# Modulation vectors multiplied on TensorE in four column groups instead of on VectorE

### Which function is being tuned?

```python
def ada_terms(cvec, w_mod, b_mod):
    m = jax.nn.silu(cvec) @ w_mod + b_mod          # 1024 -> 6 x 1024
    ...
def modulate(x, g, shift, scale):
    return rms_norm(x, g) * (1.0 + scale) + shift
...
    x = x + g1 * lat_out                            # lat_out: attention and gated delta rule
    x = x + g2 * conv_ffn(modulate(x, norm2_g[l], sh2, sc2), w_up[l], ...)
...
cs = jax.nn.silu(c)                                 # second block, two layers
for l in range(DEPTH_2):
    mod = cs @ ada_w[l] + ada_b[l]
    sh1, sc1, g1, sh2, sc2, g2 = jnp.split(mod, 6, axis=-1)
    ...
```

### What does the change do?

The eight row tiles of a unit are multiplied on TensorE. The stationary operand is the scalar column broadcast to 32 columns, the moving operand is the row tile, and tile k writes to partitions 32(k mod 4) to 32(k mod 4)+31 of a bank, so each column group accumulates two tiles. ScalarE copies the bank to SBUF, and two matmuls against a column that selects one row out of each 32 turn and add the four rows. This sum stands one place later in PE's order than the products of its unit. `ada` waits for it. The VectorE products are gone.

```diff
+    allc[:, 640] = i % 32 == 0
...
-        facc2 = sb("facc2", [P, 2, 2, UW])
+        mrow = sb("mrow", [P, 2, UW])
...
-            def fill_sum(rg, part, u):
-
-                pe.wait_ge(fill_ready, fills[0] + 1)
-                acc = facc2[:, fills[0] % 2, 0, :]
-                fills[0] += 1
-                bank = rg.take(pe, ("ada", part, u))
-                for j in range(2):
-                    ins = mm(bank[:, j:j + 1], acc[:, j * P:(j + 1) * P], ones[:, 0:1], start=True, stop=True)
-                    if j == 0:
...
+            def mod_rows(rg, part, u):
+
+                w = unit(("mod", part, u)).rearrange("p (k n) -> p k n", k=KT)
+                if part:
+                    pe.wait_ge(cs_ready, 2)
+                bank = rows_of[part, u] = rg.take(pe, ("ada", part, u))
+                for k in range(KT):
+                    g = k % 4
+                    c = cs[:, k, 0:1] if part == 0 else cs2[:, k:k + 1]
+                    ins = mm(bank[32 * g:32 * g + 32, 0:UW], c.to_broadcast([P, 32]), w[:, k, :], start=k < 4, stop=k >= 4)
+                    if k == 0:
                         pay(ins)
                 owe()
                 rg.done(("ada", part, u), ins)
+
+            def mod_sum(part, u):
+
+                mods[0] += 1
+                pe.wait_ge(mrow_ready, mods[0])
+                bank = rows_of[part, u]
+                for j in range(2):
+                    ins = mm(bank[:, UW + j:UW + j + 1], mrow[:, (mods[0] - 1) % 2, j * P:(j + 1) * P], c_all("pick", 1),
+                             start=True, stop=True)
+                    if j == 0:
+                        pay(ins)
+                ins.then_inc(mod_summed, 1)
...
+            def mod_place(n):
+                if n:
+                    mod_sum(0, 7 + n)
+                if n < 16:
+                    mod_rows(C, 0, 8 + n)
...
                     if f < FT:
                         up(f)
+                    if f >= 2:
+                        mod_sum(part, f - 2)
                     if f:
-                        fill_sum(A, part, f - 1)
+                        mod_rows(A, part, f - 1)
...
+            def mod_copy(rg, part, u):
+
+                bank = rg.full(act, ("ada", part, u))
+                if mods[0] >= 2:
+                    act.wait_ge(mod_summed, mods[0] - 1)
+                F(mrow[:, mods[0] % 2, :], bank[:, 0:UW], ACT.Copy).then_inc(mrow_ready, 1)
+                mods[0] += 1
...
-            def fill(part, u):
...
-                for i in range(KT):
-                    acc = facc2[:, n % 2, i % 2, :]
-                    c = cs[:, i, 0:1] if part == 0 else cs2[:, i:i + 1]
-                    if i < 2:
-                        ins = V.tensor_scalar(acc, w[:, i, :], c, None, ALU.mult)
-                    else:
-                        dve.wait_ge(dve_step, steps[0] - 1)
-                        ins = V.scalar_tensor_tensor(out=acc, in0=w[:, i, :], scalar=c, in1=acc, op0=ALU.mult, op1=ALU.add)
...
             def fill_place(n):
-                if n < 16:
-                    fill(0, 8 + n)
                 if n >= 1:
                     ada(0, 7 + n)
...
-                if f < 24:
-                    fill(1, f)
-                if f:
-                    ada(1, f - 1)
+                if f >= 2:
+                    ada(1, f - 2)
```

More of the change, by code:

```diff
@@ L39 @@
 NARROW = 128
-C_ALL = dict(ident=0, ones=128, ustrict=256, iota=384)
-C_ALL_W = 640
+C_ALL = dict(ident=0, ones=128, ustrict=256, iota=384, pick=640)
+C_ALL_W = 641
 C_ONE = dict(ones64=0, rot64=128, sel=256, u_fwd=512, u_bwd=640, strict_fwd=768, strict_bwd=896,
@@ L327, in build @@
         dve_step, act_step, pool_step = sem("dve_step"), sem("act_step"), sem("pool_step")
-        fill_ready = sem("fill_ready")
+        mrow_ready, mod_summed = sem("mrow_ready"), sem("mod_summed")
         cs_ready, sq_ready, root_ready, norm_out = sem("cs_ready"), sem("sq_ready"), sem("root_ready"), sem("norm_out")
@@ L543, in ada_rows @@
                 A.done(("ada", 0, u), ins)
-            fills = [0]
-            def fill_sum(rg, part, u):
-                pe.wait_ge(fill_ready, fills[0] + 1)
-                acc = facc2[:, fills[0] % 2, 0, :]
-                fills[0] += 1
-                bank = rg.take(pe, ("ada", part, u))
-                for j in range(2):
-                    ins = mm(bank[:, j:j + 1], acc[:, j * P:(j + 1) * P], ones[:, 0:1], start=True, stop=True)
-                    if j == 0:
+            mods = [0]
+            rows_of = {}
+            def mod_rows(rg, part, u):
[8 more added lines that the diff above has]
+                    if k == 0:
                         pay(ins)
@@ L866, in advance @@
                         A.done(("st", g), ins)
+            def mod_place(n):
[3 more added lines that the diff above has]
+                    mod_rows(C, 0, 8 + n)
             for what, *args in DELTA:
                 dict(prepare=prepare, level=level, advance=advance,
-                     fill=lambda n: n and fill_sum(C, 0, 7 + n))[what](*args)
+                     fill=mod_place)[what](*args)
             def head_norm_sum(j):
@@ L942, in ffn @@
                         down(f - 2)
+                mod_sum(part, 23)
             norm_sum(3)
@@ L1521, in _ @@
                     advance(*args)
+                elif what == "fill" and args[0] < 16:
+                    mod_copy(C, 0, 8 + args[0])
             def last_og():
@@ L1542, in _ @@
                     F(y, y, ACT.Silu).then_inc(silu_ready, 1)
+                    mod_copy(A, 1, f - 1)
+            mod_copy(A, 1, FT)
+            mod_copy(A, 1, FT + 1)
             norm(4)
@@ L1586, in _ @@
                         F(yc[:, f % 3, 0:T], bank[:, 0:T], ACT.Silu).then_inc(silu_ready, 1)
+                        if f:
+                            mod_copy(A, 2, f - 1)
+                    mod_copy(A, 2, FT - 1)
+                    mod_copy(A, 2, FT)
+                    mod_copy(A, 2, FT + 1)
             for tt in range(TT):
@@ L1754, in ada @@
                 bank = rg.full(dve, n)
+                mods[0] += 1
+                dve.wait_ge(mod_summed, mods[0])
                 c = slice(2 * u, 2 * u + 2)
                 if part == 0:
-                    ins = V.tensor_tensor(m1[:, c, 0], bank[:, 0:2], v(0, V_BMOD + 2 * u, 2), ALU.add)
+                    ins = V.tensor_tensor(m1[:, c, 0], bank[:, UW:UW + 2], v(0, V_BMOD + 2 * u, 2), ALU.add)
                 else:
-                    ins = V.tensor_tensor(m2[:, part - 1, c], bank[:, 0:2], v(3, V_BADA + 48 * (part - 1) + 2 * u, 2), ALU.add)
+                    ins = V.tensor_tensor(m2[:, part - 1, c], bank[:, UW:UW + 2], v(3, V_BADA + 48 * (part - 1) + 2 * u, 2), ALU.add)
                 rg.free(n, ins)
@@ L2048, in _ @@
                     V.tensor_tensor(gT[:, (f - 1) % 4, :], y[:, 0:T], y[:, T:512], ALU.mult).then_inc(gT_ready, 1)
-                if f < 24:
-                    fill(1, f)
-                if f:
-                    ada(1, f - 1)
+                if f >= 2:
+                    ada(1, f - 2)
+            ada(1, 23)
             residual(acc_jobs("ffn1"), m1[:, 40:48, 0])
@@ L2083, in _ @@
                             A.free(n, V.tensor_tensor(gT[:, f % 4, :], yc[:, f % 3, 0:T], bank[:, T:512], ALU.mult))
[L2084 to L2087, removed]
+                        if f >= 2:
+                            ada(2, f - 2)
+                    ada(2, 23)
                     residual(acc_jobs("ffn2"), m2[:, 0, 40:48])
```

### What does the profiler show before the change?

The page is one execution under the profiler, slowest core; times in us unless marked ns, Lnnn a source line. Parts: engine busy times, 40 slices in busy tenths (PEclk is TensorE's granted clock), DMA queues, the critical chain, the costliest instruction groups (busy, mean ns, idle before and its releaser), DMA issues.

```text
span 2404.7 us, 27505 instructions
## 1 busy us (share of the span) xinstructions
PE 2168.5 (90%) x10648; PEld 1795.8 (75%) x10648; DVE 1388.8 (58%) x2276; ACT 902.0 (38%) x1321; POOL 83.6 (3%) x104
## 2 busy tenths in 40 slices
PE   7899578877999989879999996799989999999997
PEld 4646377776888867568887865688878778887886
DVE  0432558673545531334335033598979889898887
ACT  3222412001111122310001122486867767686774
POOL 0000040420000000000000000000000000000000
PEclk9999689888999999999999998699999999999999
DMA  9312002123777743227777302298989989899993
GB/s 317 102 53 67 4 1 71 53 88 105 268 241 257 243 148 123 70 85 254 240 245 245 123 1 96 80 357 310 375 273 366 324 315 352 300 376 306 356 320 135
DMA packets 313710, 483.57 MB, mean 201 GB/s; under 512 B 14461, under 2 KB 202318, under 8 KB 313294
## 3 DMA queue, kind: packets, MB, share of 16 engines
q1 hardware_dynamic: 309920, 478.52, 57.6%
q10 hardware_dynamic: 3630, 2.90, 0.4%
HBM read 480.33 MB, written 1.05 MB: 200 GB/s over the span
## 4 chain that ended last, share of the span: by engine, by line
PE 83%; DVE 10%; ACT 3%; issue 2%; POOL 2%; DMA 0%; DVEq 0%; SPq 0%; ACTq 0%
PE bank L583 14%; PE bank L901 13%; PE bank L1073 10%; PE bank L1075 10%; PE bank L1074 10%; PE bank L922 6%; PE bank L967 2%; PE bank L573 2%; PE bank L817 2%; DVE facc L1741 2%; PE bank L822 2%; PE bank L629 1%; PE bank L647 1%; PE bank L1095 1%; PE bank L539 1%
## 5 line engine op out<-in xcount | busy, mean ns | idle before, releaser
L2148 DVE TENSOR_TENSOR ring_parts<-ring,ring_parts 128x1024 fp32r<-128x1024 f32 x480 | 583.2, 1224 | 100.5 <-ACT ring_parts L1609 64.3
L1609 ACT ACTIVATE ring_parts<-ring 128x1024 fp32r<-128x1024 f32 x480 | 508.7, 1061 | 191.8 <-PE bank L1075 191.4
L583 PE MATMUL bank<-arena,ring 128*128 128x256 f32 (+1 forms) x1360 | 346.7, 414 | 42.9 <-DVE arena L2019 31.4
L583 PEld LDWEIGHTS bank<-arena,ring 128*128 128x128 f32 x1360 | 263.2, 196 | 117.2 <-issue 50.2
L901 PE MATMUL bank<-arena,ring 128*128 128x256 f32 x1408 | 315.6, 383 | 6.8 <-ACT arena L1309 6.8
L1073 PE MATMUL bank<-ring_parts,xg_parts 128*128 128x512 f32 (+1 forms) x768 | 295.6, 385 | 25.9 <-DVE ring_parts L2148 18.2
L901 PEld LDWEIGHTS bank<-arena,ring 128*128 128x128 f32 x1408 | 267.7, 192 | 43.5 <-issue 7.6
L1075 PE MATMUL bank<-ring_parts,xg_parts 128*128 128x512 f32 (+1 forms) x768 | 290.0, 378 | 6.7 <-issue 6.7
L1074 PE MATMUL bank<-ring_parts,xg_parts 128*128 128x512 f32 (+1 forms) x768 | 289.0, 376 | 0.0
L1073 PEld LDWEIGHTS bank<-ring_parts,xg_parts 128*128 128x128 f32 x768 | 147.1, 192 | 53.0 <-issue 24.8
L1075 PEld LDWEIGHTS bank<-ring_parts,xg_parts 128*128 128x128 f32 x768 | 146.8, 191 | 33.7 <-issue 7.6
(11 more groups left out here) (300 smaller groups left out, 2596.9 us busy)
## 6 DMA issues: line engine op xcount, KB each, us to landing
ring<-in_moe_w_up_dram SPq DMA_DIRECT2D x176, 512.0 KB, 5.7
ring<-in_moe_w_gate_dram SPq DMA_DIRECT2D x152, 512.0 KB, 5.4
ring<-in_moe_w_down_dram SPq DMA_DIRECT2D x152, 512.0 KB, 5.6
ring<-in_ada_w_dram SPq DMA_DIRECT2D x48, 1024.0 KB, 5.2
ring<-in_w_in_dram SPq DMA_DIRECT2D x39, 1024.0 KB, 5.1
ring<-in_w_mod_dram SPq DMA_DIRECT2D x24, 1024.0 KB, 5.3
ring<-in_w_up_dram SPq DMA_DIRECT2D x22, 1024.0 KB, 5.1
ring<-in_w_out_dram SPq DMA_DIRECT2D x12, 1024.0 KB, 4.8
```

What stands on the lines that cost most here:

```text
L583: ins = mm(bank[:, 0:width], w[:, k, j * P:(j + 1) * P], h[:, k, 0:width], start=k == 0, stop=k == KT - 1)
L1609: F(wH[n % AHEAD], raw[n % HALVES], ACT.Copy).then_inc(wh_ready, 1)
L2148: V.tensor_tensor(wL[n % AHEAD], raw[n % HALVES], wH[n % AHEAD], ALU.subtract).then_inc(wl_ready, 1)
```

### How long did it take before?

| | us |
|---|---|
| median of 3 executions | 2401.86 (2396.8 to 2406.36) |
| profiled execution, its time | 2406.54 |
| its span | 2404.7 |
| PE busy | 2168.5 (90%) |
| VectorE busy | 1388.8 (58%) |
| ScalarE busy | 902.0 (38%) |
| products on VectorE in the fills, lines 1738 and 1741 together | 384 + 128 instructions, 157.6 for line 1741 |
| granted TensorE clock, mean | 0.947 of full |

### What did the forecast say?

The prediction took PE's instruction stream as the limit in the dense feed-forwards, where 48 units add 2.0 us each, with the delta stage near zero: 2402 + 96 + 2 = 2500 us, range 2430 to 2600 us.

### What happened to the run time?

Slower: a run takes 2.2% more time than it did.

| | before | after |
|---|---|---|
| median of 4 executions, us | 2401.15 | 2459.38 (2458.5 to 2461.57) |
| ratio to before, 95% interval | | 1.0225 (1.0198 to 1.0251) |
| span of the profiled execution, us | 2404.7 | 2457.6 |
| PE busy, us | 2168.5 | 2232.1 |
| VectorE busy, us | 1388.8 | 1181.0 |

What follows compares the result with a forecast made beforehand.

Steps and rivals of the forecast that it cites:

- VectorE works beside PE in the feed-forwards, so taking its products away there shortens nothing: Dense feed-forwards, 48 units: PE's instruction stream is the limit with no idle time, so removing VectorE's products saves nothing.
- Serial, a unit adds 3.5 us: Feed-forward units: 16 added records run one after another at 0.218 us each, 3.5 us a unit.
- the forecast's upper case: Whole kernel: fully serial products would give near 2595 us.
- The second record of a product waits for the first on its own group, and only the next group's first record runs beside it: 2.0 us a unit, 96 us: Feed-forward units on PE: nine steps of 0.218 us, 2.0 us a unit, 96 us for 48 units.
- The case that the forecast called full overlap: Feed-forward units: all four column groups run side by side, 0.9 us a unit, near 2435 us.
- In a level of the delta stage, 3.4 us of VectorE work hides behind PE, and only 0.9 us of it is paid: Delta stage level: PE waits only 0.88 us, so hidden 3.4 us of VectorE work buys 0.9 us.
- The delta stage nets near zero: Delta stage, 16 units: about 13 us lost in levels, 10 to 15 us given back where levels are over.
- The copies on ScalarE are hidden: ScalarE's added copies: claimed to be hidden.
- The strongest way to the other side: Full overlap adds 43 us, delta stage gives back 56 us: 2389 us; chance of faster by over 0.5% 0.04.

### Why the direction was right and the size of one term was not

The main cause of the 2.25% is that 48 of the 64 moved units stand in the two dense feed-forwards, where PE hardly ever waits, and each adds 1.09 us to PE there: 1.00 us for its products, 0.07 us for a longer sum and 0.02 us for a longer up-projection behind it. 48 x 1.09 = 52 us, and the measured ratio of 1.0225 is 54 us. With only these 48 units moved the kernel took 2456.35 us, ratio 1.0222 (1.0205 to 1.024), so the other 16 add nothing that can be measured. The forecast was 2500 us, in a range of 2430 to 2600 us; 2459 us was measured, so the forecast was 41 us too high, and one term was 44 us too large.

- "VectorE works beside PE in the feed-forwards, so taking its products away there shortens nothing": right but for the end of the first feed-forward. With six of eight VectorE products left out in these stages, the stretch of the second feed-forward's up-projections stayed at 222.90 us to the hundredth. The changed kernel has 244.35 us there, 21.45 us more for 20 units and one sum fewer. But at 846 us in the kernel before PE waited 2.76 us for VectorE's products and ran the next 32 records at a granted clock of 0.81; without the products the first feed-forward was 4.6 us shorter. The stretch behind it was 4.3 us longer, at a granted clock of 0.93 instead of 0.95, with the products left out as in the changed kernel, so in the sum nothing was won.
- "Serial, a unit adds 3.5 us": right as a bound. With the scalar broadcast to all 128 columns and no column groups, a unit held PE for 3.54 us and the kernel took 2606.70 us in one execution; the forecast's upper case was 2595 us.
- "The second record of a product waits for the first on its own group, and only the next group's first record runs beside it: 2.0 us a unit, 96 us": this step failed. It took PE for one queue that stops at the first record that must wait. The records of a unit start in four rounds of four, 216 ns apart, the records of a round 7 ns apart, and a unit takes 1.00 us. With tiles of the same group made neighbours in the order, where that rule asks for 2.8 us, a unit took 1.02 us. With the products of a unit done twice it took 1.86 us, so the price is 0.216 us a round and 0.13 us fixed. The term was 48 x 2.0 = 96 us and is 48 x 1.09 = 52 us. The case that the forecast called full overlap (2435 us, with 0.9 us a unit) had the right mechanism; it left out the fixed part and the longer neighbours, and it lies 10 us under 2402 + 43 us, a gain elsewhere that did not come.
- The Trainium skill, TensorEngine Tiling (Array Packing), section Key Properties, says that tiles operate independently, with loads and matmuls of different tiles in parallel. By that rule a unit takes 16 records / 4 = four rounds, and the trace agrees: 1.00 us against 3.54 us. The same section says that a change of tiling mode drains the engine. Next to a unit in column groups the sum took 0.43 us and the up-projection 7.01 us, next to one on the whole array 0.36 and 6.90 us; that these 0.18 us, and the 0.13 us left beside four rounds of 0.216 us, are such drains is an estimate that no run tests by itself.
- "In a level of the delta stage, 3.4 us of VectorE work hides behind PE, and only 0.9 us of it is paid": right. With six of eight products left out in the delta stage, worth 38 us of VectorE time, the stage became 19.4 us shorter and the kernel 16 us.
- "The delta stage nets near zero": right in the sum. From the kernel's start to the end of the stage it was 558.8 us instead of 558.5 us; the stage alone was 4.0 us longer. What it gained there it gave back: PE was busy for 196.8 us instead of 186.9 us from 330 to 557 us, and it got a new wait, 15 times and 14.4 us in all, for VectorE to add the bias and free the stage's only bank. A level grew by 0.65 us where 1.1 us was forecast. That a second bank would take this wait away is argued from the rows and wasn't tried.
- "The copies on ScalarE are hidden": nearly. PE waited for them seven times, 0.5 us each, 3.5 us in all, where two units follow each other with little or no other PE work between them.
- "The strongest way to the other side: full overlap, and the delta stage gives back 56 us": half of it came true. The overlap was full, and the kernel was still 54 us slower, because the delta stage had 16 to 19 us to give, not 56 us, and even those were used up by the added work.

### What carries over to other kernels?

Moving work off an engine with slack onto the engine that hardly ever waits costs nearly its full time there, however efficient the new form is: 2.36 us a unit saved by column groups made the move cheaper, not free. Before moving work, leave most of it out where it stands and read that stage and the one behind it: in the first feed-forward this won 4.6 us, of which 0.4 us was left one stage later, and the 16 to 19 us of the delta stage were the rest of what there was to win. When part of the computation is left out, compare stage by stage, since data-dependent branches later on may go another way.

### What did the runs show of the hardware?

- Four 128 x 32 column groups streamed 256 fp32 columns side by side: 16 records in 1.00 us against 3.54 us on the whole array, 3.5 times as fast. Their full-width neighbours took 0.18 us more beside them, so the place in PE's order became 2.36 us shorter and not 2.54 us.
- The order of the tiles hardly mattered: 1.00 us with the groups in turn and 1.02 us with two tiles of a group as neighbours. The Trainium skill, TensorE: Matmul & The Clock Gate, section The mechanism, says that matmuls run in strict program order, without reordering. Had a record held back those behind it, the second order would have needed 2.8 us; here the measurement decides, for column groups in fp32.
- The loads for the second round were recorded 27 to 47 ns after the unit's first matmul had started, while the matmuls of the first round were running, and none of the 16 loads (105 to 110 ns each, 1.7 us in sum) shows in the 1.00 us.
- While the granted clock was at the lower of its two levels (1.2 GHz), from 523 us in the delta stage, after PE had waited 3.35 us up to 520.23 us, the same 16 records took 1.94 us instead of 1.07 us. Windows of the changed kernel (us; busy time of PE, its loads, VectorE, ScalarE and GpSimd; granted clock; DMA share; GB/s):

```profile
510.00:520.00 10.00, 6.89 (x63) 6.80 (x61) 8.72 (x25) 0.00 (x0) 0.00 (x0) 1.00 0.40 137
520.00:523.00 3.00, 2.08 (x20) 1.42 (x20) 0.17 (x3) 0.38 (x1) 0.00 (x0) 0.70 0.25 80
523.00:527.00 4.00, 2.95 (x20) 1.61 (x20) 0.24 (x2) 0.38 (x1) 0.00 (x0) 0.50 0.76 262
```

The clock column goes from 1.00 through 0.70 to 0.50, and the records' 1.94 us stand in the last of these windows.
